# Order of the attention steps on ScalarE and TensorE, and place of four block loads and one table load, in a two-layer streaming encoder

**Profiler page.** How to read it: one execution, slowest core, us unless ns; L and a number is a source line. 1 busy time by engine, 2 the same in 40 slices (tenths; PEclk the granted TensorE clock), 3 DMA queues, 4 the chain that set the end, 5 groups by cost and what they waited for, 6 DMA issues and landing times.

```text
span 2516.0 us, 39537 instructions
## 1 busy us (share of the span) xinstructions
PE 2433.8 (97%) x16058; PEld 2215.0 (88%) x16058; DVE 1151.4 (46%) x1990; ACT 861.0 (34%) x1234; POOL 1225.3 (49%) x766
## 2 busy tenths in 40 slices
PE   8999989899999999999999999899999999999998
PEld 6999967688789788999999888788888979999998
DVE  6799568756521422534444316443543142223223
ACT  5323345654532423222222434132234243121213
POOL 5456422533365646434344658344445565444544
PEclk9999989899999999999999999999999999999999
DMA  6229775353255543444444332555552223322222
GB/s 179 91 71 328 253 194 133 91 155 109 72 164 160 175 150 99 136 139 133 132 138 123 87 98 85 165 154 159 154 159 84 79 75 118 91 78 85 77 83 72
DMA packets 413923, 322.46 MB, mean 128 GB/s; under 512 B 86752, under 2 KB 370336, under 8 KB 412592
## 3 DMA queue, kind: packets, MB, share of 16 engines
q1 hardware_dynamic: 406656, 292.07, 40.0%
q0 software_dynamic: 5936, 26.69, 2.7%
q10 hardware_dynamic: 1152, 1.18, 0.1%
HBM read 258.78 MB, written 61.10 MB: 127 GB/s over the span
## 4 chain that ended last, share of the span: by engine, by line
PE 87%; DVE 5%; POOL 2%; ACT 2%; issue 2%; DMA 2%; SPq 1%; POOLq 0%; DVEq 0%; ACTq 0%
PE ps L259 26%; PE ps L261 26%; PE ps L260 26%; PE ps L757 1%; PE ps L773 1%; DVE sa L715 1%; PE ps L1637 1%; PE ps L1631 1%; PE ps L1612 1%; POOL wlo L253 1%; PE ps L744 1%; PE ps L747 1%; DVE fbuf L345 1%; SPq L1581 1%; DMA bt<-dBT 1%
## 5 line engine op out<-in xcount | busy, mean ns | idle before, releaser
L253 POOL TENSOR_TENSOR wlo<-raw,whi 128x1024 fp32r<-128x1024 f32 x332 | 806.9, 2434 | 763.2 <-ACT whi L249 761.6
L259 PE MATMUL ps<-hB,whi 128*128 128x320 f32 (+1 forms) x1792 | 534.6, 298 | 4.0 <-POOL lB L1803 3.2
L260 PE MATMUL ps<-lB,whi 128*128 128x320 f32 (+1 forms) x1792 | 531.4, 297 | 0.0
L261 PE MATMUL ps<-hB,wlo 128*128 128x320 f32 (+1 forms) x1792 | 531.4, 297 | 0.0
L249 ACT ACTIVATE whi<-raw 128x1024 fp32r<-128x1024 f32 x332 | 346.9, 1053 | 521.0 <-PE ps L261 393.7
L1305 DVE TENSOR_TENSOR fb<-ps,ab 128x512 f32<-128x512 f32 (+2 forms) x156 | 83.6, 536 | 867.1 <-PE ps L261 788.0
L259 PE MATMUL ps<-hA,whi 128*128 128x512 f32 x896 | 357.5, 399 | 3.4 <-DVE xA L1316 1.8
L259 PE MATMUL ps<-rh,whi 128*128 128x320 f32 (+2 forms) x1032 | 343.9, 333 | 10.5 <-DVE xA L1316 5.4
L260 PE MATMUL ps<-lA,whi 128*128 128x512 f32 x896 | 350.7, 391 | 0.0
L261 PE MATMUL ps<-hA,wlo 128*128 128x512 f32 x896 | 350.4, 391 | 0.0
L259 PEld LDWEIGHTS ps<-hB,whi 128*128 128x128 f32 x1792 | 341.1, 190 | 6.8 <-POOL lB L1803 3.7
(11 more groups left out here) (315 smaller groups left out, 3502.7 us busy)
## 6 DMA issues: line engine op xcount, KB each, us to landing
raw<-in_ffn_w_gate SPq DMA_DIRECT2D x88, 512.0 KB, 4.0
raw<-in_ffn_w_up SPq DMA_DIRECT2D x88, 512.0 KB, 3.8
raw<-in_ffn_w_down SPq DMA_DIRECT2D x88, 512.0 KB, 3.3
raw<-in_ssm_w_glu SPq DMA_DIRECT2D x32, 512.0 KB, 3.9
raw<-in_ab_w_in SPq DMA_DIRECT2D x20, 512.0 KB, 4.5
raw<-in_ab_w_out SPq DMA_DIRECT2D x16, 512.0 KB, 3.9
bt<-dBT SPq DMA_DIRECT2D x16, 512.0 KB, 3.9
tm<-dT SPq DMA_DIRECT2D x16, 512.0 KB, 4.2
```

Of the source, the lines that this page charges most:

```text
L253: pool.tensor_tensor(wlo[:, slot(t), :], raw[:, t % 2, :], whi[:, slot(t), :].bitcast(F32), ALU.subtract).then_inc(sem("w_lo"), 1)
L259: pe.matmul(out, wh, rh, start=first, stop=False)
L260: pe.matmul(out, wh, rl, start=False, stop=False)
L261: return pe.matmul(out, wl, rh, start=False, stop=last)
```

**Old kernel.**

- median of 3 executions: 2517.33 us (2516.07 to 2517.76)
- profiled execution, its own time: 2517.76 us
- span in the profile: 2516.0 us
- PE busy: 2433.8 us (97%)
- DVE busy: 1151.4 us (46%)
- ACT busy: 861.0 us (34%)
- POOL busy: 1225.3 us (49%)

**Reference program.**

```python
def sb_attend(q, k, v, q_pos, k_pos):
    z = jnp.einsum('bqhd,bkhd->bhqk', q.astype(jnp.float32), k.astype(jnp.float32)) * (HEAD_DIM ** -0.5)
    mask = k_pos[None, :] < q_pos[:, None]
    log_stay = jnp.where(mask, jax.nn.log_sigmoid(-z), 0.0)
    log_after = lax.cumsum(log_stay, axis=3, reverse=True) - log_stay
    w = jnp.where(mask, jnp.exp(jax.nn.log_sigmoid(z) + log_after), 0.0)
    return jnp.einsum('bhqk,bkhd->bqhd', w, v.astype(jnp.float32))
...
    out = jnp.concatenate([att, sg], axis=-1).astype(h.dtype) @ w_out
```

**Change tried.**

- On ScalarE a step copies `wT` of unit i first, then takes both sigmoids of unit i+2. Before, the copy stood between the two sigmoids.
- On TensorE a step transposes unit i first, then makes the scores of unit i+2. Before, the scores came first.
- The four `ms` pieces of the first half move from slots 1 and 2 to slot 0, and in every slot ScalarE makes the `ms` pieces before the attention step.
- The sigmoid table, loaded before the slots, is now loaded in slot 0, between the four `ms` copies and the first sigmoid.

```diff
         def at_act(act, i):
 
+            if 0 <= i < NU:
+                u = units[i]
+                kn, m = u["vb"][0][1], len(u["vb"]) * P
+                act.wait_ge(sem("u_x"), i + 1)
+                if i >= 2:
+                    act.wait_ge(sem("u_pv"), i - 1)
+                act.activation(wT[0:kn, i % 2, 0:u["heads"], 0:m], ps[0:kn, 5:5 + u["heads"], 0:m], ACT.Copy).then_inc(sem("u_v"), 1)
             n = i + LEAD
             if n < NU:
                 u, w = units[n], units[n]["w"]
...
                 act.activation(sa[:, n % 2, 0:u["heads"], 512 - w:512], z, ACT.Sigmoid, scale=-1.0).then_inc(sem("u_s"), 1)
-            if 0 <= i < NU:
-                v = units[i]
-                kn, m = v["vb"][0][1], len(v["vb"]) * P
-                act.wait_ge(sem("u_x"), i + 1)
-                if i >= 2:
-                    act.wait_ge(sem("u_pv"), i - 1)
-                act.activation(wT[0:kn, i % 2, 0:v["heads"], 0:m], ps[0:kn, 5:5 + v["heads"], 0:m], ACT.Copy).then_inc(sem("u_v"), 1)
-            if n < NU:
                 act.activation(sb[:, n % 2, 0:u["heads"], 0:w], z, ACT.Sigmoid).then_inc(sem("u_s"), 1)
...
         def at_pe(pe, i):
+            if 0 <= i < NU:
+                at_turn(pe, i)
             if i + LEAD < NU:
                 at_scores(pe, i + LEAD)
-            if 0 <= i < NU:
-                at_turn(pe, i)
             if 1 <= i <= NU:
                 at_values(pe, i - 1)
...
+        new_slot(at=some_steps(), ms=[0, 1, 2, 3])
         new_slot(at=some_steps())
-        new_slot(at=some_steps(), ms=[0, 1])
-        new_slot(at=some_steps(), ms=[2, 3])
+        new_slot(at=some_steps())
...
         def mid_act(act):
             products_done(act)
             at_act_make(act)
-            nc.scalar.preload_act_table_set("sigmoid_and_others")
-            other_table = False
+            other_table = True
...
-                if S["at"] and other_table:
-                    nc.scalar.preload_act_table_set("sigmoid_and_others")
-                    other_table = False
-                for i in S["at"]:
-                    at_act(act, i)
                 for i in S["ms"]:
                     half, cs, src = mst_cut(i)
                     act.wait_ge(sem(f"ms_in{i if i < 4 else i % 2}"), 16 if i < 4 else 16 * (i // 2))
                     if i == 4:
                         act.wait_ge(sem("u_pv"), NU)
                     act.activation(hh[half][:, cs], src, ACT.Copy).then_inc(sem("ms_hi"), 1)
+                if S["at"] and other_table:
+                    nc.scalar.preload_act_table_set("sigmoid_and_others")
+                    other_table = False
+                for i in S["at"]:
+                    at_act(act, i)
```

**Forecast.** It took the first unit's sigmoid, scan and product to bound the front, the score-sigmoid loop the attention-only slots, and TensorE the time from 500 us. +4 - 5 + 3 = +2 us on 2517.3 gave 2519 us, range 2509 to 2529.

**Effect.** New time over old: 1.006, so slower.

The changed kernel took 2532.55 us (median of 4, 2530.01 to 2534.25) against 2517.47 us before: 15.1 us more, ratio 1.006, 95% interval 1.0047 to 1.0073.

What follows compares the result with a forecast made beforehand.

Steps and rivals of the forecast that it cites:

- The attention-only slots: Loop of scores and sigmoids: wT copy leaves between the sigmoids, worth 8 us over ten steps; less VectorE waits, 5 us gained.
- The steps between dense groups: From 500 us, TensorE-bound: scores no longer fill transposes' waits for VectorE, and the norm lies between stages; 3 us lost.
- The front: 310 to 331 us: first sigmoid about 6 us later behind four copies and the table load, partly hidden; 4 us lost.
- The strongest way to the other side: Front hides behind input DMA, dense stage loses nothing, attention-only slots give the full 8 us: 2509 us.

**Why the prediction was wrong.**

It forecast 2 us more, 2519 us, in a range of 2509 to 2529 us. The kernel took 2532.55 us, 15.1 us more than before.

The main cause: on TensorE, the transposes of unit i (one block of the attention) were put ahead of the scores of unit i+2. TensorE works through its queue in order, and the transposes need VectorE's product of unit i, which is often late. Where the scores, which need nothing of it, used to run in that wait, TensorE now stands empty, and the scores, their two sigmoids and the next scan all begin later. With this order alone the kernel took 2532.47 us, 14.9 us more than before, and TensorE's waits for the product rose from 7.6 to 32.9 us between 305 and 735 us, while the waits of scores for the second sigmoid fell only from 19.9 to 2.9 us. With the whole change made but for this order, the kernel took 2525.70 us, so that 6.9 us come back with it. ScalarE's new order and the late front cost the rest: run one at a time they took 6.5 and 2.3 us.

With half of VectorE's scans and products left out, the same order cost 3.9 us, so its price hangs on VectorE's work. The 11.0 us between the two figures do not measure VectorE's lateness alone: in the attention-only steps 7 to 16 of the half-work pair the order gained 3.5 us, with the same idle time of TensorE and a granted clock of 1.00 instead of 0.85. From step 39 to 55, beside dense groups, the clock was nearly the same in all four kernels (0.99 and 1.00), and there the order cost 5.7 us with the full work and 2.7 us with half of it. No run holds the clock fixed, nor moves only the product.

The Trainium skill says in "PSUM — Partial Sum Buffer", section "Engine vs sequencer instructions", that matmuls start and complete in program order. The trace agrees: in the changed kernel the scores at 684.80 us, free to go since long before, start behind transposes that had waited 2.37 us.

Point by point:

- *The attention-only slots, forecast at 5 us gained: wrong in direction, the step that failed.* The argument was that the wT copy (0.81 us) leaves the stretch between the two sigmoids, that TensorE's 9.7 us of waiting for the second one would shrink, and that the new wait for VectorE would take back 3 us. The copy did leave, and the waits for the sigmoid vanished. But from 360 to 405 us transposes waited 9.4 us for VectorE in their place, where the two kinds of wait had come to 9.1 us before. The prediction reasoned from the scans of the 512-wide unit (2.33 us). The long wait, once in a round of four units of widths 128 to 512, was at the 384-wide unit, whose scans stand in VectorE's queue behind a subtraction that waits for a ScalarE copy: with TensorE's order alone VectorE waited 2.87 us for that copy, and TensorE then 2.21 us for the product. The sum also had no term for TensorE's clock. From step 7 to step 16 TensorE's idle time did fall, from 7.9 to 5.8 us, but its busy time rose from 24.3 to 27.1 us, as the granted clock was 0.77 instead of 0.89. From step 3 to step 15 the changed kernel lost another 0.7 us in all, although the late front was being made good there. These are single traces, and no run shows how much of the clock's fall the change causes.
- *ScalarE's order was counted as a gain only.* Alone it cost 6.5 us (2524.06 us). With the scores ahead of the transposes on TensorE, a copy ahead of both sigmoids makes them wait for the transposes too: in one step 2.7 us passed from the end of the scores to the first sigmoid, where it was 0.1 us or less. From step 7 to 16 that kernel lost 5.6 us, 2.7 us in idle time of TensorE and 2.9 us in busy time at a lower granted clock (0.82 against 0.89). With both orders changed, the two losses fall on the same stretch and do not add: changing everything but TensorE's order took 2525.70 us, and the whole change 2532.55 us.
- *No term for `outA`.* Between steps 15 and 24, where the second part of the first projection runs beside the steps, the changed kernel fell back another 3.8 us; from step 16 to 24 its transposes waited 4.1 us for VectorE, against 1.0 us before. The sum had nothing for it.
- *The steps between dense groups, forecast at 3 us lost: right mechanism, mis-sized.* Seven and a half us were lost between steps 39 and 55. The wait for VectorE grew from 2.5 to 6.9 us, 4.4 us. The rest, 3.1 us, is busy time of TensorE (126.8 us before, 129.9 us after). Part of it is the clock: in one step, the only one of these in which it fell, the way from the last dense matmul to the next grew by 2.6 us, though the visible wait grew by 1.0 us; the granted clock was 0.50 for about 3 us behind the wait, against 1.00 before. The Trainium skill describes these two levels, 1.2 and 2.4 GHz, in "TensorE: Matmul & The Clock Gate", section "What's actually happening", as a gate that follows how busy the array has been. The trace agrees: TensorE had stood all but empty from 682 us to 683.95 us, and the clock fell to the lower level at 685 us. Half speed for 3 us is worth about 1.5 us (an estimate from these rows); where the other half of the 3.1 us of busy time comes from is not shown.
- *The front, forecast at 4 us lost: right mechanism, half the size.* The first sigmoid came 8.7 us later, not 6, because each of the last three copies also waited for its block to land (0.55 to 1.29 us each). Yet the front alone cost 2.3 us (2519.86 us): the first copy of transposed weights was 5.3 us late and by step 9 only 0.8 us. The blocks made early took away 1.2 us that TensorE had waited for their low parts (`lA`) in the first projection, and TensorE's idle time from step 0 to 3 fell from 1.9 to 0.1 us. From step 3 to 7 another 1.4 us came back, with 1.0 us more idle time and 2.4 us less busy time, at a granted clock of 1.00 instead of 0.83. The trace is of the fastest execution of that kernel, 2517.38 us, so where the rest of the 2.3 us lies is not shown.

The strongest way to the other side was put at 2509 us: the copy leaves ScalarE's loop at full worth and the front hides. No part of the change that was run alone gained anything.

**What to carry to other kernels.**

In an in-order queue, put the work that is ready ahead of the work that waits for the slowest producer. A reorder that shortens one engine's wait must be priced by the wait that ends last after it: write the new loop out across all engines, with all that stands ahead of the producer's work in its own queue. Where TensorE stands idle often, read its granted clock beside its waits: here the clock took back in the attention-only steps what shorter waits had gained. Two reorders that load the same loop should be measured apart and together, as here 14.9 and 6.5 us came to 15.1 us with the front included.

**What the runs showed of the hardware.**

VectorE's scans of one form took very different times. The first two 128x128 scans took 4.77 us together in the kernel before, while GpSimd was busy with `wlo` from 312.87 to 317.68 us, and 0.74 us in the changed kernel, where GpSimd had just finished:

```profile
312.87 4.81 POOL L253 TENSOR_TENSOR wlo<-raw,whi 128x1024 fp32r<-128x1024 f32 x2 [7.17 <-ACT whi L249]
...
313.18 4.77 DVE L715 TENSOR_TENSOR_SCAN sa<-sa 128x128 f32<-128x128 f32 x2 [26.44 <-ACT sa L680]
```
```profile
323.74 0.74 DVE L714 TENSOR_TENSOR_SCAN sa<-sa 128x128 f32<-128x128 f32 x2 [34.20 <-ACT sa L687]
```

In the changed kernel one 512-wide scan took 3.05 us at 679.50 us, beside `wlo`, and 1.27 us at 692.27 us with GpSimd idle; in the kernel before, the scan of the same late step took 3.08 us. This would be part of why the product is late in both kernels, and of why a first sigmoid 8.7 us later gave a first transpose only 4.2 us later. No run changed GpSimd's work alone, so the link is seen in the traces and not tested.
